# Issuing the second head chunk of a hybrid pooling and attention layer from ScalarE's DMA queue instead of SyncE's

**Profiler page.** One profiled execution on the slowest core, in us unless ns is written; L12 is line 12 of the kernel. 1 busy time (PEld: TensorE's weight loads), 2 busy tenths in 40 slices (PEclk: granted clock), 3 DMA queues, 4 the chain that ended last, 5 costly groups with the idle time before them and its releaser, 6 DMA issues.

```text
span 107.5 us, 1852 instructions; the slowest of 8 cores (104.5 to 107.5 us)
## 1 busy us (share of the span) xinstructions
PE 95.8 (89%) x658; PEld 89.0 (83%) x658; DVE 82.0 (76%) x135; ACT 66.2 (62%) x143; POOL 58.4 (54%) x55
## 2 busy tenths in 40 slices
PE   4999999999999996998999997698799999999600
PEld 3798899999999995998999996598787878799500
DVE  1506576757789999999919998999999469649790
ACT  4307485799858949999699987699544590000020
POOL 1002100067999538999779999999885200005060
PEclk9999999999999999999999999999999999999965
DMA  2899999931899998009880899600008600000225
GB/s 50 198 231 315 314 340 329 303 145 33 185 237 303 360 364 305 34 12 332 265 364 8 284 247 390 256 0 3 0 0 337 249 0 0 6 0 0 113 82 195
DMA packets 6516, 19.32 MB, mean 180 GB/s; under 512 B 707, under 2 KB 2028, under 8 KB 6380
## 3 DMA queue, kind: packets, MB, share of 16 engines
q1 hardware_dynamic: 6508, 19.21, 55.1%
HBM read 18.15 MB, written 1.06 MB: 179 GB/s over the span
## 4 chain that ended last, share of the span: by engine, by line
PE 61%; POOL 16%; issue 7%; DMA 7%; DVE 4%; ACT 2%; SPq 0%; DVEq 0%; ACTq 0%
PE acc L450 27%; POOL w_lo L1064 7%; DMA head_stage<-weights 7%; PE acc L571 6%; PE acc L573 6%; PE acc L572 6%; PE v_ps L450 4%; PE t_ps L434 3%; ACT w_hi L632 2%; POOL band_hi L1110 2%; PE t_ps L618 2%; POOL win_a L1085 2%; POOL pooled_lo L1095 2%; DVE head_stage L994 1%; DVE head_stage L998 1%
## 5 line engine op out<-in xcount | busy, mean ns | idle before, releaser
L450 PE MATMUL acc<-x_hi,w_hi 128*128 128x256 f32 (+5 forms) x136 | 37.5, 294 | 0.7 <-DVE gate_p L836 0.7
L450 PE MATMUL acc<-x_hi,w_lo 128*128 128x256 f32 (+5 forms) x136 | 36.8, 289 | 0.0
L450 PE MATMUL acc<-x_lo,w_hi 128*128 128x256 f32 (+5 forms) x136 | 36.7, 289 | 0.0
L1064 POOL TENSOR_TENSOR w_lo<-w_stage,w_hi 128x1024 fp32r<-128x1024 f32 x8 | 19.8, 2490 | 14.2 <-ACT w_hi L632 14.2
L450 PEld LDWEIGHTS acc<-x_hi,w_hi 128*128 128x128 f32 x136 | 25.9, 192 | 1.9 <-DVE gate_p L836 0.9
L450 PEld LDWEIGHTS acc<-x_lo,w_hi 128*128 128x128 f32 x136 | 26.0, 193 | 0.0
L450 PEld LDWEIGHTS acc<-x_hi,w_lo 128*128 128x128 f32 x136 | 26.0, 193 | 0.0
L632 ACT ACTIVATE w_hi<-w_stage 128x1024 fp32r<-128x1024 f32 x16 | 16.6, 1052 | 3.5 <-DMA w_stage<-weights 1.9
L810 DVE TENSOR_TENSOR w_lo<-w_stage,w_hi 128x1024 fp32r<-128x1024 f32 x8 | 10.5, 1334 | 2.8 <-ACT w_hi L632 2.8
L632 ACT ACTIVATE w_hi<-head_stage 128x512 fp32r<-128x512 f32 (+2 forms) x14 | 11.1, 798 | 2.2 <-DMA head_stage<-weights 2.1
L571 PE MATMUL acc<-w_hi,mix_hi 128*128 128x512 f32 (+1 forms) x32 | 11.8, 369 | 0.0
(11 more groups left out here) (120 smaller groups left out, 209.2 us busy)
## 6 DMA issues: line engine op xcount, KB each, us to landing
w_stage<-weights SPq DMA_DIRECT2D x16, 512.0 KB, 9.5
head_stage<-weights SPq DMA_DIRECT2D x6, 512.0 KB, 7.2
head_stage<-head SPq DMA_DIRECT2D x6, 448.0 KB, 10.3
head_stage<-x_rows SPq DMA_DIRECT2D x1, 1024.0 KB, 9.0
head_stage<-head SPq DMA_DIRECT2D x2, 256.0 KB, 4.7
head_stage<-ln_g SPq DMA_DIRECT2D x1, 512.0 KB, 7.8
head_stage<-ln_b SPq DMA_DIRECT2D x1, 512.0 KB, 9.2
out<-head_stage SPq DMA_DIRECT2D x1, 512.0 KB, 2.9
```

The source lines that it names most:

```text
L450: return mm(to, w[:, i % RING, k * P:(k + 1) * P], x[:, k, first:], start=start, stop=stop)
L1064: tt_(out=w_lo[:, i % RING, :], in0=staged(i), in1=w_hi[:, i % RING, :].bitcast(F32), op=ALU.subtract).then_inc(w_split_pool, 1)
```

**Old kernel.**

- median of 2 runs: 109.07 us (108.28 to 109.86)
- the profiled execution's own time: 109.46 us
- its span, slowest core (core 6): 107.5 us (cores 104.5 to 107.5)
- busy share PE / DVE / ACT / POOL: 89% / 76% / 62% / 54%
- granted TensorE clock, core 6: 0.980
- DMA queue q1 (all transfers of the program): 19.21 MB, 55.1% of 16 engines' span
- chain that ended last: PE 61%, POOL 16%, issue 7%, DMA 7%, DVE 4%, ACT 2%
- head chunks, issue to landing (median): 448 KB: 10.3 us; 256 and 192 KB: 4.7 us

**Reference program.**

```python
def hybrid_layer(x, ln_g, ln_b, w_in, pool_w, pool_scale, sinks, w_out, rel_bias):
    h = x @ w_in                                     # (1, 2048, 1024) @ (1024, 2304), float32
    u_pool, g_pool, q, k, v, g_attn = jnp.split(h, IN_SPLITS, axis=-1)
    y_pool = multiscale_pool(u_pool, pool_w, pool_scale) * jax.nn.silu(g_pool)
    y_attn = sliding_window_gqa(q, k, v, sinks, rel_bias) * jax.nn.silu(g_attn)   # window 128, 8 query heads, 2 kv heads
    y = jnp.concatenate([y_pool, y_attn], axis=-1) @ w_out
    return layer_norm(DEEPNORM_ALPHA * x + y, ln_g, ln_b)
```

**Patch.** The two transfers of the second chunk (the 128x384 activations and the 128x512 weights of k = 1) are taken out of SyncE's stream and put at the head of ScalarE's, on ScalarE's own DMA queue. Their sizes, destinations and semaphores are the same. SyncE goes from the first chunk straight to the third. ScalarE issues them before it waits for the first chunk.

```diff
@@ sync
             load_head(0, slice(0, XT + P), head_loaded[0])
             load_head(0, slice(XT + P, XT + HT * P), rest_loaded)
-            load_head(1, slice(0, XT), second_loaded)
-            load_head(1, slice(XT, XT + HT * P), head_loaded[1])
             for k in range(2, KT):
                 load_head(k, slice(0, XT + HT * P), head_loaded[k])
@@ scalar
             copy = lambda o, i: nc.scalar.activation(o, i, ACT.Copy)
 
+            def load_second():
+
+                act.dma_start(head_stage[:, 1, 0:XT], head[1, :, 0:XT]).then_inc(second_loaded, 16)
+                act.dma_start(head_stage[:, 1, XT:], head[1, :, XT:]).then_inc(head_loaded[1], 16)
+
             def split_first():
                 act.wait_ge(head_loaded[0], 16)
@@ scalar
+            load_second()
             split_first()
             for k in range(1, KT):
                 split_head(k)
```

**Effect.** Change in run time: +3.8%.

The kernel after takes 112.99 us (median of 11 runs, 112.38 to 113.21) against 108.73 us (10 runs) for the kernel before: 1.0376 times as long, 95% interval 1.0337 to 1.0415. The profiled execution took 113.03 us; its cores span 108.4 to 111.3 us, where those of before spanned 104.5 to 107.5. The mean granted clock is nearly the same (0.964 to 0.993, before 0.980 to 0.988). In some executions of these kernels the cores of one die show a lower granted clock and the time is some per cent longer: every ratio, interval and profile here is of the others, so that a ratio need not be the quotient of the medians beside it, and those executions move a median of the kernel before by about 0.1 us at most.

The account below looks back on a forecast made before the run. It took TensorE to work nearly without a break after the opening; -0.35 us at best from the fourth chunk's wait and +0.2 to +0.6 us from the shared start gave about +0.3 us, likeliest 109.4 us, range 108.2 to 110.9.

Parts of the forecast that it names:

- TensorE hardly waits for the second chunk: Program opening: eight filler matmuls, 7.75 to 9.74 us, cover an earlier second chunk; gain at most the sliver beyond.
- ScalarE's two issues cost nothing: ScalarE before its 1.28 us table load: two issues take 0.9 us of 1.85 us idle, leaving 0.95 us slack.
- the first part of the first chunk would come 0.6 to 0.9 us later: Opening transfers: 192 to 256 KB of the second chunk travel beside the first chunk's activations at 241 to 323 GB/s.
- The sum: Whole kernel: -0.35 us at best, +0.2 to +0.6 us from the shared start, about +0.3 us.
- the shared start: Opening: two chunks now start together, delaying the first chunk's activations; costs +0.2 to +0.6 us.
- the likeliest case: Whole kernel: likeliest time 109.4 us; within 2% given 0.85.
- the strongest way to the other side: First chunk's second part meets the 73 and 108 GB/s stretch, lands near 7 us; chain +2.5 us, 111.6 us; over-2%-slower chance 0.11.
- the filler hands a delay on: Fillers behind the first chunk: perhaps half a microsecond of the first chunk's delay shows and is passed on.

**Why the prediction was wrong.**

The forecast was 109.4 us, about no change; the kernel takes 112.99 us, 3.8% more. The main cause: the second chunk's 448 KB, issued from 0.8 us on, on a queue of their own, travel beside the first chunk and no longer behind it, so the first chunk's second part is rounded by ScalarE at 7.84 us instead of 4.81 (means of the eight cores), TensorE stands still for it and does the work behind it partly or wholly at its lower clock, and its start on the second chunk goes from 9.32 to 13.71 us. With only one queue, but the first chunk's second part issued behind the second chunk, the kernel took 113.2 us: the order of the bytes is enough to cause the loss, and no cost of a second queue as such is needed. In the profiled execution of every kernel measured, each core ended 95.6 to 97.9 us after TensorE's start on the second chunk, so that start sets the time.

The 4.4 us of that start come from three terms (means over the cores). The data are 3.0 us later. The rest of the first chunk, from that rounding to the fillers, takes 3.06 us instead of 2.55. The eight filler matmuls take 2.96 instead of 2.00. Overlap at the ends takes 0.1 off the sum of 4.5.

Point by point:

- That TensorE hardly waits for the second chunk was right: before, its products followed the eight fillers directly on six cores and waited 0.3 us on two (cores 0 and 5), so issuing it earlier had little to gain.
- That ScalarE's two issues cost nothing was right. They took 0.40 and 0.46 us on core 2, the table load ended at 3.00 us, and the first chunk arrived at 4.1 us at the earliest.
- That the first part of the first chunk would come 0.6 to 0.9 us later was right: 4.55 us on the mean instead of 3.85.
- **The step that failed** was to stop there. The sum charged the shared start to the first chunk's first part alone and left its second part, 192 KB issued at 1.24 us, out of the likeliest case. That part has up to 704 KB beside or ahead of it (256 of its own chunk, 448 of the second), and lands when nearly all 896 KB have: at the rates that the profile before showed (241, 323, 73, 108, 214 and 292 GB/s in the slices from 2 to 8 us) this point is at 6.7 us. Most of the delay could be read from rows that were at hand; the measured landing was later still, 7.7 us on the slowest core, when some 1,220 KB had moved, so transfers issued behind that part had taken a share as well. The case was named as the strongest way to the other side, with a landing near 7 us, but held unlikely (0.11 for all times over 2% slower) and priced at 111.6 us.
- That way was still 1.4 us too cheap. It had the data 2.5 us late (3.0 us were measured) and put TensorE's clock behind the gap at nothing (0.5 us in the rest of the first chunk and 1.0 us in the fillers were measured). TensorE stood still for 1.8 to 2.6 us. On four cores (0, 3, 6 and 7) it had reached the higher of its two clock levels, 2.4 GHz, ahead of that gap and fell to the lower, 1.2 GHz, soon behind it. Core 0 of the kernel after shows it, first in products and fillers, then in the windows of the same core (us from and to, length, PE busy, PEclk as the granted clock, DMA share, GB/s):

```profile
5.19 0.34 PE L448 MATMUL acc<-x_hi,w_lo 128*128 128x384 f32 x1
8.11 0.50 PE L448 MATMUL acc<-x_hi,w_hi 128*128 128x256 f32 x2 [2.58 <-ACT w_hi L630]
...
9.46 0.52 PE L448 MATMUL v_ps<-x_lo,w_hi 128*128 128x384 f32 x1
...
10.53 2.66 PE L616 MATMUL t_ps<-q,k 128*128 128x512 f32 x8
13.03 0.57 PE L448 MATMUL acc<-x_hi,w_hi 128*128 128x384 f32 x3
13.44 0.34 PE L448 MATMUL v_ps<-x_hi,w_hi 128*128 128x384 f32 x1
```

```profile
8.00:8.50 0.50, 0.39 (x3) 1.00 0.99 316
8.50:9.00 0.50, 0.50 (x3) 0.50 0.86 337
9.00:10.00 1.00, 1.00 (x6) 0.50 1.03 306
10.00:11.00 1.00, 1.00 (x5) 0.50 0.99 312
11.00:12.00 1.00, 1.00 (x4) 0.54 1.01 298
12.00:13.00 1.00, 1.00 (x6) 1.00 1.01 301
```

  One product of 128x384 takes 0.34 us ahead of the idle 2.58 us, 0.52 at 9.46 us, and 0.34 again at 13.44 us. The granted clock is 1.00 when TensorE takes up work at 8.11 us, 0.50 from 8.5 us and 1.00 again from 12 us. On the other four cores (1, 2, 4 and 5), the slowest, core 2, among them, TensorE had not reached the higher level: the last product ahead of the gap already took 0.52 us, as did those behind it, and the level rose only in or behind the fillers. Their granted-clock row reads 1.00 all the while, so on them the level is seen only in durations. On core 2 the eight fillers took 3.46 us, 0.43 us each. The Trainium skill (TensorE: Matmul & The Clock Gate, "Wait — 56ns, not 53.3ns?") puts a matmul of 512 columns at 426.7 ns at that level, and the trace agrees with 3.46 / 8 = 0.43 us. Before the change the eight fillers took 1.98 to 2.02 us on every core. With five extra matmuls put into the gap of the changed kernel they went back to 2.01 us and the kernel took 111.3 us against 108.4 for before on that chip.
- That the filler hands a delay on was right. With ten more fillers in the kernel before and no transfer touched, the time rose by 2.3 us for 2.3 us of fillers. With the fillers moved from behind the first chunk into the gap (five in the gap, none behind) the changed kernel took 109.5 us in one execution, 1.5 us above before on that chip.

How two queues share was measured in three ways. With both started at 0.8 us, first transfers take about as long, and so do second transfers (4.2 and 4.3, 6.5 and 7.1 us from issue to landing on the slowest core). With ScalarE's two transfers issued 0.3 us later (1.08 and 1.51 us), the first chunk's second part was rounded at 4.8 to 5.4 us on four cores and at 6.6 to 7.4 us on the other four; time 111.0 us against 108.4. Why so small a shift takes 1.8 us off the mean delay stays open. With only 192 KB on ScalarE's queue it was rounded at 5.73 us on the mean; time 110.4 us. The Trainium skill (DMA: Bandwidth & Descriptors, "Issuing engines are not separate DMA queues") says that transfers started by ScalarE, SyncE or GpSimd run on the same 16 DMA engines and interleave, whichever engine issued them. The trace agrees: in their first 7 us the eight cores moved 1,019 KB on the mean before and 1,078 KB after (slices of 1 us summed), and what changed is mostly the order within them.

**What to carry to other kernels.**

A queue in order is also a priority. Before a transfer is moved to another engine's queue, list the transfers that its bytes will now run beside, add those bytes to what each of them has ahead, read the new landing off the measured GB/s by slice, and do so for every part that TensorE waits for, the small late one too. Take that landing as the earliest: here it gave 6.7 us, and 7.7 us was measured. A gap that this opens in front of TensorE is to be priced with the matmuls behind it at their slower duration. Here the fixed filler work did better where the wait is (109.5 us in one execution) than behind it (113.0 us). Whether an edit moved an issue is to be read from the trace: here an activation written ahead of two DMA starts did not hold them back.

**What the runs showed of the hardware.**

- A second queue brought little extra bandwidth at the start: 1,078 KB by 7 us on the mean of eight cores (1,014 to 1,121) against 1,019 KB (865 to 1,149), and each core of both kernels had a slice of 1 us below 175 GB/s between 4 and 7 us.
- With ScalarE's queue issued 0.3 us behind SyncE's, which transfer lands first differs from core to core within one execution: the same part was rounded at 4.8 us on one, at 7.4 us on another. With no such shift it was 7.3 us or later on all eight.
- A DMA that ScalarE issues did not wait for the activation written ahead of it: the issue came at 1.08 us, the activation at 2.09 us, behind a table load that ran from 0.80 to 2.08 us.
- After 2.58 us without work TensorE took up work at the higher clock level and fell to the lower 0.4 us later (granted clock 0.50 from 8.5 us on core 0); a product that had taken 0.34 us then took 0.52. With part of the gap filled (1.21 us idle was left on core 1) it took 0.34 behind the gap.
- A granted clock of 1.00 at the start of a trace is no proof of the higher level: on core 2 it read 1.00 while the same product took 0.52 us and eight fillers 3.46 us.
